# An encoder block on eight cores: queries, keys, values and pooling channels in one program with the attention, and the norm at the end as columns

### What is the reference?

```python
h = rmsnorm(concat(meta_tokens, x), norm_mix)          # L = 16 + 2048
proj = h @ w_in                                        # 1024 -> q 512, k 128, v 128, u 512
q = axial_rope(rmsnorm(q, q_norm)); k = axial_rope(rmsnorm(k, k_norm))   # 8 heads of 64, 2 for k and v
attn = rmsnorm(softmax(q k^T / 8) v, attn_out_norm)
pool = rmsnorm((window_mean(u) - u) @ w_pool, pool_scale)                # windows of 2, 4, 8, 16
h_res = h_res + concat(attn, pool) @ w_out
gu = rmsnorm(h_res, norm_ffn) @ w_ffn_in
h_res = h_res + (silu(gu[:2816]) * gu[2816:]) @ w_ffn_down
out = rmsnorm(h_res, norm_final)[16:]                  # all float32
```

### What was edited?

- `project` and `attend_and_feed` become one program (`encode`); the engines go from one part to the next without a common end.
- Order on TensorE: queries, keys and values, and the pooling channels last. The chunks of step 0 lie among the last keys and values and the pooling channels. 20 small products stand ahead of everything.
- Keys, values and queries are no longer copied out of PSUM by ScalarE: VectorE reads them there, with the gains put into the rope table, and takes over the values' split. The low parts of the tokens' tiles, shared by VectorE and GpSimd before, are all on GpSimd.
- The last norm: sums of squares as a column (one number for each partition) by products with a single column of ones; root and reciprocal of 128x2; a diagonal matrix and a product with ones spread them over the partitions again.

```diff
+        WARM = 20; U_POOL = (1, 3, 5, 7); SQ_DVE = (6, 10)
...
     # SyncE: loads
         for i in range(OWN_PARTS):
             sp.dma_start(part(m.x_own, i), ...)
+            for w in range(PART * i, PART * (i + 1)):
+                sp.dma_start(w_raw[:, w, :], a["w_qu"][w]).then_inc(w_in[w], 16)
+        for h in range(2):
+            sp.dma_start(wkv_raw[:, h * half:(h + 1) * half, :], ...)
...
+        load_u(0)     # the pooling weights, after all tokens
+        load_u(1)
...
     # VectorE
-            def split(t):
-                dve.wait_ge(x_hi_done, t - CT + 1)
-                hi, lo = hi_lo(t)
-                dve.tensor_tensor(lo, raw_tile(t), hi.bitcast(F32), ALU.subtract).then_inc(x_lo_even, 1)
...
         def key_post(i):
+            both = ps[0:r, i % KV_RING, :].rearrange("p (t s g n) -> p t s g n", t=CT, s=2, g=KV)
+            k, v = both[:, 0:n, 0], both[:, 0:n, 1]
+            dve.wait_ge(k_sq_done, i + 1)
+            link(dve.tensor_reduce(ssh[0:r, 0:n], k_sq[0:r, 0:n], AX.X, ALU.add))
+            dve.scalar_tensor_tensor(ssh[0:r, 0:n], ss[...], HD * EPS / D, ssh[0:r, 0:n], ALU.mult, ALU.add)
+            for j in range(n):
+                last = dve.tensor_scalar(m.v_hi[0:r, :, t0 + j, 0:HD], v[:, j], rs[...], None, ALU.mult)
+            link(last)
+            dve.tensor_tensor(whole(t1), k, rope[..., 0:HD], ALU.mult)
+            for j in range(n):
+                dve.tensor_tensor(half(whole(t2)[:, j]), turned(k[:, j]), sin, ALU.mult)
+            for j in range(n):
+                last = dve.scalar_tensor_tensor(m.v_lo[0:r, :, t0 + j], v[:, j], rs[...], m.v_hi[...], ALU.mult, ALU.subtract)
+            last.then_inc(kv_read, 1)
+            link(dve.tensor_tensor(t1, t1, t2, ALU.add))
+            dve.wait_ge(head_sd, i + 1)
+            link(dve.reciprocal(rsh[0:r, 0:n], sdh[0:r, 0:n]))
+            dve.tensor_tensor(k_tok[0:r, i % 2, 0:n], whole(t1), rsh[...], ALU.mult).then_inc(k_post, 1)
...
+        for i in range(1, PAIRS):
+            if i >= 3:
+                key_lo(i - 3)
+            if i == TAIL_AT + 1:
+                tail_maximum()
+            if i == PAIRS - 1:
+                split_u(0)
+                chunk_maximum(2)
+                chunk_maximum(3)
+                split_u(2)
+            key_post(i - 1)
+            if 2 * i + 4 in SQ_DVE:
+                square(2 * i + 4)
+            if i + 1 < PAIRS:
+                norms(i + 1)
+            if i == PAIRS - 2:
+                chunk_maximum(0)
+                chunk_maximum(1)
+        key_lo(PAIRS - 3)
+        key_post(PAIRS - 1)
+        key_lo(PAIRS - 2)
+        split_u(4)
+        split_u(6)
+        key_lo(PAIRS - 1)
+        for c in range(HG, 2 * HG):
+            chunk_maximum(c)
...
     # GpSimd
+        for t in range(CT, NT):
+            split(t)                      # 14 tiles, x_lo
+            if t == CT + 3: query_out(0)
+            if t == CT + 5: query_out(1)
+        ...                               # gain_u, split_u of U_POOL; then scales u out of u_sb
...
     # TensorE
+        for _ in range(WARM):
+            pe.matmul(ps[:, NORMS, 0:P], ones[:], ones[:], start=True, stop=True)
         for k in range(KT):
             queries(k)
-            for k in range(KT):
-                pool_input(k)
         for i in range(PAIRS):
             for j in range(len(tiles(i))):
                 keys_values(i, j)
+                if i == PAIRS - 2 and j == 0:
+                    pe.wait_ge(k_lo_done, 5)
+                    first_chunk(0)
+                    first_chunk(1)
+                if i == PAIRS - 1 and j == 0:
+                    first_chunk(2)
+                    first_chunk(3)
             if i >= 2:
                 turn_keys(i - 2)
+            if i == NORMS_AT: spread_norms()
+            if i == TURN_AT:
+                pe.wait_ge(q_post, CT)
+                turn_q()
+            if i == TAIL_AT:
+                pe.wait_ge(k_lo_done, 2)
+                score_tail()
+        pe.wait_ge(m.chunk_max, HG)
+        for k in range(3):
+            pool_input(k)
+        turn_keys(PAIRS - 2)
+        for k in range(3, 6):
+            pool_input(k)
+        turn_keys(PAIRS - 1)
+        pool_input(6)
+        pe.wait_ge(k_lo_done, PAIRS)
+        for c in range(HG, 2 * HG):
+            first_chunk(c)
+        pool_input(7)
...
-            turn_q(0, 0)
-            for c in range(CHUNKS):
-                score_chunk(0, 0, c)
-                if c == 0:
-                    score_tail(0, 0)
+            first_tensor(pe, lambda: turn_q(0, 0), lambda: score_tail(0, 0), first_chunk)
             turn_max(0, 0)
...
     # the last norm, TensorE
-                last = pe.matmul(ps[:, OUT_SUMS, 0:OWN], ones[:], sq_x3[:, k, :], start=k == 0, stop=k == KT - 1)
+                for h in range(CT):
+                    last = pe.matmul(ps[:, OUT_SUMS + h, 0:1], sq_x3[:, k, tokens(h)], ones[:, 0:1], start=k == 0, stop=k == KT - 1)
             last.then_inc(ss3_done, 1)
+            for h in range(CT):
+                pe.wait_ge(diag3_done, h + 1)
+                pe.matmul(ps[:, OUT_NORMS, tokens(h)], ones[:], rs3_diag[:, tokens(h)], start=True, stop=True).then_inc(rsb3_done, 1)
+            pe.matmul(ps[:, OUT_NORMS + 1, 0:OWN], ones[:], rs3_diag[:], start=True, stop=True).then_inc(rsb3_done, 1)
     # VectorE
-                dve.reciprocal(rs3[:, tokens(h)], rs3[:, tokens(h)]).then_inc(rs3_done, 1)
+            dve.reciprocal(rs3[:], rs3[:]).then_inc(rs3_done, 1)
+                dve.tensor_scalar(rs3_diag[:, tokens(h)], ident[:], rs3[:, h:h + 1], None, ALU.mult).then_inc(diag3_done, 1)
-                    dve.scalar_tensor_tensor(y_out[:, k, :], x2[:, k, :], g_final[:, k:k + 1], rs3[:], ALU.mult,
+                    dve.scalar_tensor_tensor(y_out[:, k, :], x2[:, k, :], g_final[:, k:k + 1], ps[:, OUT_NORMS, 0:OWN], ALU.mult,
                                              ALU.mult).then_inc(y_out_done, 1)
```

More of the change, by code:

```diff
@@ L656, in attend_and_feed, with encode @@
+def encode(nc, m, a):
     W = HG * P
@@ L664, in attend_and_feed @@
     TAIL_AT, Q2_AT = 8, 15
+    FIRST_BANKS = (4, 6, 4, 6, 0, 2, 0, 2)
+    FIRST_MAX, K_ONE_PARTS, K_ONE_AT = 0, (0, 7 * OWN, L), 8
     OUT_AT, LAST_OUT_AT = (14, 16), (13, 15)
@@ L689, in attend_and_feed @@
         ident, ps, q_raw, eps, ones = m.ident, m.ps, m.q_raw, m.eps, m.ones
+        q_hi, mx, mx_all = m.q_hi, m.mx, m.mx_all
+        with ExitStack() as first:
+            project(nc, m, a, sem, lambda n, s, d=F32: first.enter_context(nc.sbuf_tensor(n, s, d)))
+        first_sync, first_scalar, first_vector, first_gpsimd, first_tensor = m.project
         with ExitStack() as attention:
             sb = lambda n, s, d=F32: attention.enter_context(nc.sbuf_tensor(n, s, d))
+            k_one = sb("k_one", [HD + 1, KV, L], F32R)
             probs = sb("probs", [P, P_RING, W])
@@ L727, in attend_and_feed @@
             sq_x3 = sb("sq_x3", [P, KT, OWN])
-            rs3 = sb("rs3", [P, OWN])
+            rs3 = sb("rs3", [P, CT])
+            rs3_diag = sb("rs3_diag", [P, OWN])
+            rs3_b = sb("rs3_b", [P, OWN])
             root = sb("root", [P, 1])
@@ L813, in load_w @@
                 sp.dma_start(dst, src).then_inc(m.w_in[w % RAW], 16)
+            first_sync(sp)
+            for dst, src in ((m.g_mix, "mix_norm"), (m.g_ffn, "norm_ffn"), (m.g_final, "norm_final")):
+                sp.dma_start(dst[:], a[src]).then_inc(m.gains_in, 16)
+            sp.wait_ge(m.k_post, PAIRS)
+            sp.wait_ge(m.u_used, KT)
             sp.dma_start(corr[:], a["corr"]).then_inc(const_in, 16)
             sp.dma_start(wp_raw[:], a["w_pool"].rearrange("g p n -> p g n")).then_inc(const_in, 16)
-            for dst, src in ((m.g_mix, "mix_norm"), (m.g_ffn, "norm_ffn"), (m.g_final, "norm_final")):
-                sp.dma_start(dst[:], a[src]).then_inc(m.gains_in, 16)
+            sp.wait_ge(m.x_lo_done, NT - CT)
+            for k in (KT - 2, KT - 1):
+                m.wait_u_low(sp, k)
             for w in range(RAW):
@@ L837, in _, with ones_row @@
         def _(pool):
-            pool.memset(k_one[HD:HD + 1].bitcast(F32), 1.0).then_inc(ones_set, 1)
-            pool.wait_ge(ones_set, 1)
+            def ones_row(g):
+                pool.memset(k_one[HD:HD + 1, g].bitcast(F32), 1.0).then_inc(ones_set, 1)
+                pool.wait_ge(ones_set, g + 1)
+            first_gpsimd(pool, ones_row)
             pooling_windows(pool, m, window_sums, corr, wp_raw, const_in, windows)
@@ L873, in _ @@
             pool.wait_ge(out_scaled, len(POOL_OUT))
-            for h in range(CT):
-                pool.wait_ge(rs3_done, h + 1)
-                for k in POOL_OUT:
-                    pool.tensor_tensor(y_out[:, k, tokens(h)], y_out[:, k, tokens(h)], rs3[:, tokens(h)], ALU.mult).then_inc(y_out_pool, 1)
+            pool.wait_ge(rsb3_copied, 1)
+            for k in POOL_OUT:
```

(54 more changed lines are left out.)

1001 lines of the change are left out of this document (487 added, 514 removed).

### What does the profiler show before the change?

How to read it: one execution, slowest core, us unless ns; L and a number is a source line. 1 busy time by engine, 2 the same in 40 slices (tenths; PEclk the granted TensorE clock), 3 DMA queues, 4 the chain that set the end, 5 groups by cost and what they waited for, 6 DMA issues and landing times.

```text
span 480.9 us, 7361 instructions; the slowest of 8 cores (475.5 to 480.9 us)
## 1 busy us (share of the span) xinstructions
PE 433.9 (90%) x2866; PEld 391.6 (81%) x2866; DVE 315.9 (66%) x413; ACT 263.0 (55%) x432; POOL 167.3 (35%) x157
## 2 busy tenths in 40 slices
PE   3689789976799999999959989999999999999992
PEld 3579689973377787777649979999999999999991
DVE  5357687975696568766899976655555555556644
ACT  4496487735177767677925654444444444444441
POOL 0034777864844343244724421212121121211202
PEclk9979988885578888888959989999999999999997
DMA  7899967001910000000114536655555656554002
GB/s 208 254 312 334 327 251 254 2 0 30 297 49 1 0 0 2 0 1 0 44 46 131 180 127 186 192 186 184 184 197 184 184 184 189 189 185 129 1 1 87
DMA packets 21074, 63.86 MB, mean 133 GB/s; under 512 B 3088, under 2 KB 4368, under 8 KB 20144
## 3 DMA queue, kind: packets, MB, share of 16 engines
q1 hardware_dynamic: 21040, 63.40, 41.9%
HBM read 62.34 MB, written 1.05 MB: 132 GB/s over the span
## 4 chain that ended last, share of the span: by engine, by line
PE 64%; DVE 10%; issue 2%; ACT 1%; DVEq 0%; ACTq 0%
PE ps L70 14%; PE ps L72 14%; PE ps L71 13%; PE ps L896 4%; PE ps L930 3%; PE ps L921 3%; PE ps L922 3%; PE ps L931 3%; PE ps L932 3%; DVE p_lo L784 2%; DVE mx L1199 2%; DVE rden L1227 1%; PE ps L1063 1%; DVE o_sb L1231 1%; PE ps L885 1%
## 5 line engine op out<-in xcount | busy, mean ns | idle before, releaser
L872 POOL TENSOR_TENSOR silu<-silu,rs 128x256 f32<-128x256 f32 x22 | 31.2, 1418 | 151.2 <-ACT silu L1175 151.2
L1077 ACT ACTIVATE probs<-ps 128x512 f32<-128x512 f32 (+1 forms) x68 | 40.5, 596 | 38.3 <-PE ps L922 38.1
L784 POOL TENSOR_TENSOR p_lo<-probs,p_hi 128x512 fp32r<-128x512 f32 (+1 forms) x29 | 37.9, 1306 | 59.4 <-ACT p_hi L65 59.4
L1199 DVE TENSOR_REDUCE mx<-ps 128x1 f32<-128x1024 f32 x32 | 38.7, 1221 | 17.8 <-PE ps L896 17.7
L65 ACT ACTIVATE rounded<-ws_raw 128x1024 fp32r<-128x1024 f32 x33 | 34.7, 1055 | 26.2 <-PE ps L72 26.2
L784 DVE TENSOR_TENSOR p_lo<-probs,p_hi 128x512 fp32r<-128x512 f32 (+1 forms) x39 | 30.9, 801 | 17.4 <-ACT p_hi L65 17.3
L65 ACT ACTIVATE p_hi<-probs 128x512 fp32r<-128x512 f32 (+1 forms) x68 | 42.1, 624 | 0.0
L930 PE MATMUL ps<-p_hi,v_hi 128*128 128x512 f32 (+1 forms) x68 | 31.6, 465 | 5.9 <-DVE p_lo L784 5.8
L70 PE MATMUL ps<-wkv_hi,rounded 128*128 128x256 f32 x112 | 34.6, 309 | 0.1
L71 PE MATMUL ps<-wkv_lo,rounded 128*128 128x256 f32 x112 | 33.9, 302 | 0.0
L72 PE MATMUL ps<-wkv_hi,x_lo 128*128 128x256 f32 x112 | 33.8, 301 | 0.0
(11 more groups left out here) (252 smaller groups left out, 1564.3 us busy)
## 6 DMA issues: line engine op xcount, KB each, us to landing
ws_raw<-in_w_stream SPq DMA_DIRECT2D x74, 512.0 KB, 4.7
x_tok<-in_x_tok SPq DMA_DIRECT2D x16, 512.0 KB, 10.8
ws_raw<-in_x_rest SPq DMA_DIRECT2D x7, 1024.0 KB, 15.6
ws_raw<-in_w_qu SPq DMA_DIRECT2D x16, 256.0 KB, 9.5
x_own<-in_x_own SPq DMA_DIRECT2D x4, 288.0 KB, 7.0
q_raw<-in_w_kv SPq DMA_DIRECT2D x2, 512.0 KB, 11.1
rope<-in_rope SPq DMA_DIRECT2D x1, 720.0 KB, 20.9
out_x<-y_out SPq DMA_DIRECT2D x2, 256.0 KB, 2.2
```

The source lines that it names most:

```text
L784: subtract(p_lo[0:r, n % RING, :], probs[0:r, n % P_RING, :], p_hi[0:r, n % RING, :].bitcast(F32), ALU.subtract).then_inc(pool_lo_done if ...
L1199: dve.tensor_reduce(mx[:, g, h, half:half + 1], ps[:, 2 * half:2 * half + 2, :].rearrange("p b n -> p (b n)"), AX.X, ALU.max).then_inc(chu ...
```

### What were the times without the change?

| what | number |
|---|---|
| time, median of 3 runs | 480.92 us (480.25 to 481.23) |
| the profiled execution's own time | 483.45 us |
| its span on the slowest core | 480.9 us |
| TensorE busy | 433.9 us (90%), 2,866 matmuls |
| VectorE busy | 315.9 us (66%) |
| ScalarE busy | 263.0 us (55%) |
| GpSimd busy | 167.3 us (35%) |
| first attention score (step 0) issued to TensorE | 129.24 us |
| sums of the last norm begin on TensorE | 468.34 us |

### What happened to the run time?

Run time went up by 1.5%.

The kernel after the change took 488.36 us (487.25 to 488.55) against 481.08 us (480.25 to 481.23) for the kernel before in the same comparison: a ratio of 1.015, interval 1.012 to 1.018. It became about 7 us slower; the forecast was 23 us faster. The medians are of all runs; the ranges and the ratio leave out disturbed (slow) runs, one of each kernel here, and so do the ratios of the experiments.

A forecast was written before the change was run, and what follows sets the result against it. Attention and feed-forward, from about 130 us on, were taken as bound by TensorE and left alone; the gain lay before. Sum: 480.9 - 23 (first score) + 1.5 (windows) - 1 (end), about 458 us, range 451 to 467.

The forecast's parts named there:

- Windows may cost the first step 1 or 2 us.: Attention's first step: GpSimd's pooling windows end later after the change, which may cost 1 or 2 us.
- First score 23 us earlier.: Ahead of attention: the first attention score, at 129.24 us before, was to come at about 106 us, 23 us earlier.
- the gap: Last 30 us before the first score, TensorE busy only 12.43 + 6.66 us; about 14 us of pooling products were to move in.
- keys and values end near 83 us: Key and value stage: its end, soon after 102 us before, was to come near 83 us.
- 5 to 7 of the 13.7 us of waiting for weights come back.: Early in the kernel: TensorE lost 13.7 us waiting for the weights' low parts; 5 to 7 us were to be regained.
- The end 1 us shorter.: Tail: two reciprocals of 1.77 us and part of 3.47 us of sums give way to small operations, saving about 1 us.
- the engines of one pair block each other, 10 us a pair, 485 us: Key stage rival: VectorE and GpSimd block each other, some 10 us a pair, first score after 130 us; slower: chance 0.05.

### Why was the prediction wrong?

The kernel was forecast to become 23 us faster and became 7 us slower. Two steps failed: the gain ahead of attention, reckoned at 23 us, was 2.5, and the cost in attention, reckoned at 1 or 2 us, was 10.3.

The main cause of the slowdown is a stall of TensorE in the first step of attention. GpSimd makes every second low part of the probabilities from key tile 8 on, and the change put GpSimd's windows of the pooling branch right ahead of them, since the pooling products now come last. In one trace the windows run from 132.4 to 153.9 us, and TensorE stands 10.4 us in a single wait for the low part behind them; before, GpSimd was through at 137.2 and idle for 8.2 us until that low part could be made. With only these low parts given to VectorE the kernel took 1.0021 times the time before instead of 1.0152: 6.2 of the 7.2 us of loss.

The parts add up: with the first score 2.5 us earlier and attention 10.3 us longer it is 7.8 us, and from the last score to the end little changed (244.6 and 244.85 us, medians of the 8 cores); the times of runs under equal conditions differ by 7.3. The 10.3 us are a balance that also holds the clock. Before, TensorE worked 19.1 of the 30 us up to 130 us, and the granted clock was 0.50 (1.2 GHz) from 126 to 136 us, into attention. After the change it worked 24.5 of these 30 us, and attention began at 1.00 (2.4 GHz). But behind the wait of 10.4 us it had 0.50 for the next 5.1 us, from 155.4 to 160.5.

Point by point:

- **"Windows may cost the first step 1 or 2 us."** This is the step that turned the sign. The forecast named this mechanism, that windows which end later delay attention, and did not work out its size: attention lasted 107.8 us instead of 97.5 in runs under equal conditions, 10.3 us more. The sum to make was: pooling products end, plus a load that is issued only then (4.9 to 6.4 us), plus 22 us of windows, against the time at which step 0 reaches key tile 8 (in one trace the products end at 125.4 us, the load has landed at 132.2, the windows end at 153.9, and TensorE stood from 145.0). With the pooling channels put ahead of the keys again attention took 100.45 us, so most of the 10.3 us hang on that order. Some 5 us stay when GpSimd has no low parts in that step (102.75 us of attention). TensorE then waits 4.7 us for VectorE, and the trace shows VectorE beside the windows: a subtraction of four columns took 2.11 us instead of 0.17 and ended with a GpSimd instruction of 2.66 us. So the windows still cost, by another way; no run took them away to show how much.
- **"First score 23 us earlier."** It came 2.5 us earlier, at 125.3 us. The pooling products did move into the gap as forecast. From the last product of the keys and values to the first score it is 24.5 us, where the forecast counted 23. But the step "keys and values end near 83 us" failed: the last of these products begins at 100.8 us, after 102.95 before (medians of the 8 cores, as all that follows). The stage began 22 us earlier as meant (21.1 us after 43.0) and lasted 80 us instead of 60. The forecast took it as bound by TensorE, whose waits would shrink; it is held by what the other engines and the loads bring. From 30 to 50 us TensorE worked only 9.4 of 20 us, after 19.2 before: the first wait there is for the load of the other cores' tokens, which the pooling products had covered until then. Behind that the last six pairs take 7.6 us each, where the forecast reckoned with under 7. Leaving out two thirds of the pooling products brought the first score just 3 us nearer. Making GpSimd's low parts of the tokens an eighth as long brought a pair from 7.6 to 6.5 us, the first score from 124.6 to 117.65 us and the ratio from 1.0021 to 0.9876 (both with attention's first low parts already on VectorE). Of these 7 us about 4 or more are put down to VectorE standing still: it has operations with both inputs in SBUF in every pair, and one of four columns took 4.01 us beside two low parts of GpSimd (0.15 us at its shortest). With GpSimd busy for as long, but with writes, that operation took at most 0.41 us, a pair 6.7 us, and the first score came at 120.7 us. The other 3 us are put down to GpSimd's own 2.43 us a tile in the chain, most of it at the start of the stage.
- **What of the 23 us stays open.** Even with the short low parts the first score is at 117.65 and not at 106 us. The key stage is then 73 us long and not 60, and the hole from 30 to 50 us is there as before (TensorE works 10.5 of 20 us); by its size it is most of what is missing, but no run closed it. Leaving out 14 loads of token tiles for the norm gave 4.5 us and rounding two tiles earlier about 2, each by itself. Neither took that hole away, and the loads left out could not: the load for which TensorE waits there stands ahead of them in the queue. Whether it can come earlier, and whether VectorE can do the rope table's gains at another time (4.5 us ahead of the first keys, where TensorE waits 5.7), was not tried.
- **"5 to 7 of the 13.7 us of waiting for weights come back."** It is listed with 0.8 us, but 7.45 of the 13.7 us were the time until the first low part of the weights is made; the 20 small products that now stand ahead of everything fill it, and the first product of the queries comes at 7.72 us instead of 7.45. The 5.7 us that stood ahead of the pooling products are gone as forecast, and brought nothing: TensorE waits 9.0 us for low parts of the tokens at the keys and values. One wait was replaced by the next.
- **"The end 1 us shorter."** 0.6 to 0.75 us from the start of the sums on, but not seen in the total. The reciprocals fell from 1.77 to 0.18 us as reckoned. The sums did not: 32 matmuls of one column took 3.63 us, 16 of 256 columns had taken 3.62.
- **The other side, "the engines of one pair block each other, 10 us a pair, 485 us".** Given one chance in twenty, and near the truth in the key stage: the blocking was there, at 7.6 us a pair. That its time was nearly hit is luck: the key stage only used up the gain, with the wait for a load as a part of it, and the stall in attention, which is no part of this rival, made the loss.

The trace agrees with the Trainium skill's page "SBUF — State Buffer" here. Its section "Who interferes with whom" says: "A DVE instruction with two SBUF inputs contends with a GpSimd instruction that reads SBUF, not with one that only writes it". The 4.01 us beside subtractions and the 0.41 us at most beside memsets are both halves of that sentence. Of two operations 256 columns wide, the one with both inputs in SBUF took up to 2.36 us beside the subtractions, the one with an input in PSUM never over 0.43 us.

### What carries over to other kernels?

When a stage is moved behind another, follow all that comes after it on every engine, with the loads it releases, up to the next work that the bounding engine waits for there: moving these products cost little, the 22 us of GpSimd work behind them stalled attention by 10. Ask, too, what the moved stage had covered where it stood: here it was a load, and the keys that moved up into its place waited for it. A wait that ends is worth only the distance to the next wait of that stage, so list what each engine does for one round of the stage, not what the bounding engine waits for. Give the low-priority engine work that only writes, or keep the other's operands in PSUM, where VectorE has small steps in a chain beside it.

### What did the runs show of the hardware that was not expected?

- A VectorE instruction on four columns took 4.01 us (0.15 to 0.16 us undisturbed). It started 0.8 us into the first of two GpSimd subtractions that follow each other (4.80 us together) and ended with the second. The Trainium skill's page "SBUF — State Buffer", section "SBUF: two separate sides", tells of a lock held "for the whole instruction"; in this row VectorE stood for the rest of one instruction and all of the next.
- Single-column matmuls are not cheap: 32 of them in 3.63 us are 113 ns each, and the weight loads beside them ran for 3.66 us; 16 matmuls 256 wide took 226 ns each (3.62 us). The trace lists two matmuls for each of these products in the code.
